# One ring order for the front of a transformer layer: modulation tiles moved into the p and q projections, value projections put among the value pages and the prompt attention

**Trace summary.** The page is one execution under the profiler, slowest core; times in us unless marked ns, Lnnn a source line. Parts: engine busy times, 40 slices in busy tenths (PEclk is TensorE's granted clock), DMA queues, the critical chain, the costliest instruction groups (busy, mean ns, idle before and its releaser), DMA issues.

```text
span 2210.0 us, 28195 instructions
## 1 busy us (share of the span) xinstructions
PE 2047.2 (93%) x11647; PEld 1358.6 (61%) x11647; DVE 1018.5 (46%) x1689; ACT 144.7 (7%) x346; POOL 421.7 (19%) x393
## 2 busy tenths in 40 slices
PE   5799999984998899999999999999999999999995
PEld 0266677752665477998989999997444433333333
DVE  0302000020002368767888847733777644444445
ACT  1100001020001200000001010000000000000001
POOL 0000232363000033222323311100111221111110
PEclk6899999997999899999999999999999999999998
DMA  9955697999563789999999999956999999999995
GB/s 390 421 213 228 237 379 314 387 353 378 211 240 159 321 347 402 421 421 420 416 421 420 420 386 395 401 209 247 370 380 378 365 422 422 421 421 421 421 421 200
DMA packets 123107, 784.66 MB, mean 355 GB/s; under 512 B 15408, under 2 KB 19632, under 8 KB 36480
## 3 DMA queue, kind: packets, MB, share of 16 engines
q1 hardware_dynamic: 67568, 447.37, 51.0%
q0 software_dynamic: 55440, 335.86, 37.3%
HBM read 777.90 MB, written 5.28 MB: 354 GB/s over the span
## 4 chain that ended last, share of the span: by engine, by line
PE 59%; DMA 32%; DVE 4%; POOL 2%; issue 2%; ACT 0%; SPq 0%; DVEq 0%; POOLq 0%; ACTq 0%
PE PS L677 22%; PE PS L973 17%; DMA ring<-peer_v,uidx 16%; DMA ring<-u_tiles 10%; PE PS L989 7%; DMA ring<-w_ada 4%; PE PS L951 3%; PE PS L603 3%; DVE big L1385 2%; POOL ring L361 2%; PE PS L992 2%; DMA ring<-cache_v,pg_i 1%; PE PS L703 1%; DMA ring<-cache_k,pg_i 1%; PE PS L898 1%
## 5 line engine op out<-in xcount | busy, mean ns | idle before, releaser
L973 PE MATMUL PS<-hT,ring 128*128 128x160 f32 x4096 | 578.9, 301 | 24.2 <-DMA ring<-u_tiles 24.1
L973 PEld LDWEIGHTS PS<-hT,ring 128*128 128x128 f32 x4096 | 559.2, 190 | 35.9 <-issue 35.6
L989 PE MATMUL PS<-ring,big 128*128 128x512 f32 x1024 | 471.7, 603 | 21.0 <-DMA ring<-peer_v 20.5
L1385 DVE SCALAR_TENSOR_TENSOR big<-ring,big 128x2048 f32<-128x2048 f32 x128 | 300.7, 2349 | 215.1 <-DMA ring<-peer_v,uidx 214.5
L677 PE MATMUL PS<-hT,ring 128*128 128x288 f32 x1536 | 381.8, 408 | 0.0
L989 PEld LDWEIGHTS PS<-ring,big 128*128 128x128 f32 x1024 | 184.2, 190 | 282.7 <-issue 197.3
L677 PEld LDWEIGHTS PS<-hT,ring 128*128 128x128 f32 x1536 | 289.0, 190 | 100.0 <-issue 23.0
L1374 DVE SCALAR_TENSOR_TENSOR ring<-ring,big 128x2048 f32<-128x2048 f32 x128 | 291.5, 2290 | 113.2 <-DMA ring<-peer_u,uidx 111.4
L384 POOL DMA_INDIRECT ring<-peer_u,uidx x128 | 173.3, 1354 | 713.8 <-DVE ring L1374 441.4
L384 POOL DMA_INDIRECT ring<-peer_v,uidx x128 | 124.6, 974 | 635.0 <-DVE big L1385 611.3
L992 PE MATMUL PS<-ring,big 128*32 128x512 f32 x1024 | 136.4, 605 | 0.0
(11 more groups left out here) (261 smaller groups left out, 1017.7 us busy)
## 6 DMA issues: line engine op xcount, KB each, us to landing
ring<-u_tiles SPq DMA_DIRECT2D x128, 1024.0 KB, 13.3
ring<-peer_v SPq DMA_DIRECT2D x128, 1024.0 KB, 14.9
ring<-w_ada SPq DMA_DIRECT2D x96, 1024.0 KB, 12.5
ring<-w_in SPq DMA_DIRECT2D x32, 1024.0 KB, 5.5
ring<-w_out SPq DMA_DIRECT2D x16, 1024.0 KB, 4.8
ring<-w_pq SPq DMA_DIRECT2D x16, 1024.0 KB, 9.0
xT<-x_t SPq DMA_DIRECT2D x1, 2304.0 KB, 26.9
kv_out<-big SPq DMA_DIRECT2D x1, 2304.0 KB, 11.1
```

The lines of the kernel that those rows point to most:

```text
L973: last = mm(PS[:, bank, 0:ND], ring[:, r, P * k:P * (k + 1)], hT[:, k, P:NT], start=(k == 0), stop=(k == KC - 1))
L989: mm(PS[:, j, :], W[:, n, 0:P], ring[:, r, 512 * j:512 * (j + 1)], start=(n == 0), stop=(n == KEYS - 1), skip_group_check=True)
L1385: v.scalar_tensor_tensor(h2n, ring[:, r, :], act[:, n:n + 1], h2n, ALU.mult, ALU.add).then_inc(used[r], 1)
```

**Timings so far.**

| | us |
|---|---|
| median of 3 runs | 2209.49 (2205.14 to 2209.78) |
| profiled execution, its own time | 2211.82 |
| its span, first to last instruction | 2210.0 |
| TensorE busy | 2047.2 (93%) |
| VectorE busy | 1018.5 (46%) |
| GpSimd busy | 421.7 (19%) |
| DMA | 784.66 MB, mean 355 GB/s |

**Computes.**

```python
ada = (silu(c) @ w_ada + b_ada)            # 9 rows x 6 pieces of 2048
sh1, sc1, gt1, sh2, sc2, gt2 = split(ada, 6)
h = rmsnorm(x, g_pre_mix) * (1 + sc1) + sh1
u = h @ w_in                               # q, k, v (8 heads x 128), forget gates, pool input p
att, pool = mixer(q, k, v, logf, p)        # prompt: causal over 256 tokens
                                           # sampled: 8 cached pages of 128 keys, and the new keys
m = concat(att, pool) @ w_out
x = x + gt1 * rmsnorm(m, g_post_mix)
h2 = rmsnorm(x, g_pre_ffn) * (1 + sc2) + sh2
f = peer(h2); x = x + gt2 * rmsnorm(f, g_post_ffn)
```

**Modification.** The phases go. `ring_order()` writes one list of all 208 tiles ahead of PEER; tile n lies in slot n % 8, whatever it is. Every loop of the front is unrolled, and `cstage` with its copies goes.

- *project*: three pieces of the modulation (2, 3, 4) with the 16 chunks of p and q, W A A A, and A A A A behind each fifth W. A piece is turned behind the next W, and kept by VectorE (`keep_ada`) in three new places.
- *keys*: eight times W K K K K, with two page steps. The pool map stands behind the fourth, the scores of the new keys behind the last.
- *values*: the eight value chunks one per head, with that head's prompt attention and 0 to 3 page steps (`PAGE_STEPS`). v is transposed head by head (`turn_v`), in PSUM banks 4 and 5 alternately. The product with the new values moves behind all pages (`sampled_new`): four matmuls of 128 rows and 512 columns in place of sixteen of 32 rows.
- *out*: O only. The first two chunks begin with the pool half of their contraction, ahead of the heads. `kv_out` is sent behind the fourth O's filling.
- *last*: piece 5, 16 A. Its first eight tiles are filled ahead of SP's wait for the last O, the others behind `sk_in`.

The two halves of sampled softmax are reduced together (`negmax_ready` is raised by 2), and the buffers `S_sb` and `PTs` lie elsewhere.

```diff
+PAGE_STEPS = (0, 2, 3, 3, 3, 3, 2, 0)
+Tile = namedtuple("Tile", "slot turn gather count")
+Peer = namedtuple("Peer", "gathers inc base used0")
+
+
+def ring_order():
+
+    chunks, tiles = list(range(24, 32)) + list(range(8)), []
+    for piece in range(2, 5):
+        for n in range(5):
+            tiles.append(("W", chunks.pop(0)))
+            tiles += [("A", piece * KC + m) for m in range(3 * n, KC if n == 4 else 3 * n + 3)]
+    project = tiles + [("W", chunks.pop(0))]
+    keys = [t for i in range(8) for t in [("W", 8 + i)] + [("K", 4 * i + m) for m in range(4)]]
+    values, page = [("W", 16)], 0
+    for h, pages in enumerate(PAGE_STEPS):
+        if h + 1 < HEADS:
+            values.append(("W", 17 + h))
+        values += [("V", m) for m in range(2 * page, 2 * (page + pages))]
+        page += pages
+    return {"first": [("A", n) for n in range(2 * KC)], "project": project, "keys": keys, "values": values,
+            "out": [("O", n) for n in range(KC)], "last": [("A", 5 * KC + n) for n in range(KC)]}
+
+
+ORDER = ring_order()
...
+            for kind, n in ORDER[part][start:end]:
+                if kind in tables:
+                    t = TILES[kind, n]
+                    sp.wait_ge(used[t.slot], t.turn + 1)
+                    sp.dma_start(ring[:, t.slot, :], tables[kind][n]).then_inc(landed[t.slot], 16)
+
...
+        stream("project", 0, 32)
...
+        stream("project", 32)
...
+        stream("keys", 0, 11)
...
+        stream("keys", 11)
+        stream("values")
+        stream("out", 0, 4)
+
+        for b in (4, 5):
+            sp.wait_ge(emptied[b], 1 + 4)
...
+        stream("out", 4)
+        stream("last", 0, 8)
+
+        used_tile(sp, ("O", KC - 1))
         sp.dma_start(skT, sk_in).then_inc(sk_ready, 16)
-        stream("ada5", lambda kind, n, i: w_ada[i * SLOTS + (5 * KC + n)])
+        stream("last", 8)
...
+        def gather_pages(kind, table):
+
+            for n in range(4 * PAGES):
+                t = TILES[kind, n]
+                pool.wait_ge(used[t.slot], t.turn + 1)
+                for m in range(2):
+                    pool.indirect_dma_start(
+                        out=ring[:, t.slot, 1024 * m:1024 * (m + 1)], out_offset=None, in_=table,
+                        in_offset=bass.IndirectOffsetOnAxis(ap=pg_rows[:, 2 * n + m:2 * n + m + 1], axis=0),
+                    ).then_inc(gathered[t.slot], 16)
+
...
+        projected = [n for kind, n in ORDER["project"] if kind == "W"]
+        for w, n in enumerate(projected):
+            keep_u(n, w % 4)
+            if w % 5 == 4:
+                keep_adanat(3 + w // 5)
+        for i in range(4):
+            keep_u(8 + i, i % 2)
 
         for n in range(8):
...
+        unit_exp(0)
+        unit_exp(1)
+
+        a.wait_ge(pool_sent, 16)
+        keep_u(16, 4)
+        keep_psT(0)
+        for h in range(HEADS):
+            keep_pT(h)
+            if h + 1 < HEADS:
+                unit_exp(2 * h + 2)
+                unit_exp(2 * h + 3)
+            if h == 0:
                 keep_psT(1)
-            if u >= 3 and u % 2 and (u - 3) // 2 < HEADS:
-                keep_pT((u - 3) // 2)
-            if u >= 5 and u % 2 and (u - 5) // 2 < HEADS:
-                keep_att((u - 5) // 2)
-            if u == 8:
+            if h + 1 < HEADS:
+                keep_u(17 + h, 4 + (h + 1) % 2)
+            if h == 3:
                 a.wait_ge(den_ready, 1)
                 keep_og(0)
-        keep_og(1)
...
+        def project(key, bank, src):
+
+            pe.wait_ge(emptied[bank], fills[bank] + 1)
+            fills[bank] += 1
+            landed_tile(pe, key)
+            r = TILES[key].slot
+            chunk(r, bank, src).then_inc(used[r], 1)
...
-                last.then_inc(new_done, 1)
-
+        w = 0
+        for kind, n in ORDER["project"]:
+            if kind == "A":
+                if n % KC == 0:
+                    pe.wait_ge(ada_kept, n // KC + 1)
+                    ada_edge(True)
+                ada_tile(n)
+                if n % KC == KC - 1:
+                    ada_edge(False)
+            else:
+                project(("W", n), w % 4, hT)
+                w += 1
+                if w >= 6 and w % 5 == 1:
+                    turn_ada(3 + w // 5 - 1)
+
+        for i in range(8):
+            project(("W", 8 + i), i % 2, hT)
+            pe.wait_ge(qz_ready, 1)
+
+            pe.wait_ge(k_kept, i + 1)
+            k_page(2 * i, 0)
+            k_page(2 * i + 1, 1)
+            if i == 3:
                 pe.wait_ge(pooled_ready, 1)
                 pe.wait_ge(wpool_ready, 16)
...
+        def turn_v(h):
+
+            bank = 4 + h % 2
+            pe.wait_ge(emptied[bank], fills[bank] + 1)
+            for t, rows in enumerate(TILE_ROWS):
+                last = nc.tensor.transpose(PS[0:rows, bank, P * t:P * t + P], uT[:, 16 + h, P * t:P * t + rows], ident)
             last.then_inc(vnT_done, 1)
 
 
...
+        def sampled_new(g):
+
+            for c in range(2):
+                last = mm(PS[:, (4, 6)[g] + c, :], PnT[:, g, :], vnat[0:32, 2, 512 * c:512 * (c + 1)],
+                          start=(g == 0), stop=True, skip_group_check=True)
+            last.then_inc(vnew_done, 1)
+
+
         scores(0)
         scores(1)
-        pe.wait_ge(vn_kept, 2)
-        pe.wait_ge(vn1_kept, 1)
-        pe.wait_ge(exp_ready, 4)
-        turn_sampled_p(1)
-        pe.wait_ge(psT_kept, 2)
-
-        pe.wait_ge(ada_kept, 5)
-        for u in range(UNITS):
-            turn_p(u)
-            if u + 2 < UNITS:
-                scores(u + 2)
-            if u % 2 and u >= 3:
-                attend((u - 3) // 2)
-            if u == 8:
-                pe.wait_ge(og_kept, 1)
-            sampled_page(u)
-        attend(HEADS - 1)
-
-
-        pe.wait_ge(att_kept, HEADS)
+        pe.wait_ge(k_kept, 9)
+        project(("W", 16), 4, hT)
+        pe.wait_ge(ada_kept, 6)
+        turn_sampled_p(0)
+        turn_v(0)
+        page = 0
+        for h in range(HEADS):
+            turn_p(2 * h)
+            turn_p(2 * h + 1)
+            if h + 1 < HEADS:
+                scores(2 * h + 2)
+                scores(2 * h + 3)
+            if h == 0:
+                turn_sampled_p(1)
+            if h + 1 < HEADS:
+                if h >= 1:
+                    pe.wait_ge(vn_kept, h)
+                project(("W", 17 + h), 4 + (h + 1) % 2, hT)
+            if h == 0:
+                pe.wait_ge(psT_kept, 2)
+            for _ in range(PAGE_STEPS[h]):
+                if page == PAGES:
+                    pe.wait_ge(og_kept, 1)
+                sampled_page(page)
+                page += 1
+            if h + 1 < HEADS:
+                turn_v(h + 1)
+            else:
+                pe.wait_ge(vn_kept, HEADS)
+                sampled_new(0)
+                sampled_new(1)
+            attend(h)
...
+        assert tuple(fills[0:4]) == OUT_FILLS
+
+        def out_opens(n):
+            landed_tile(pe, ("O", n))
+            pe.wait_ge(emptied[n % 4], fills[n % 4] + 1)
+            fills[n % 4] += 1
+
+        pool_then_heads = list(range(8, KC)) + list(range(8))
+
+        def out_part(n, part):
+
+            r = TILES["O", n].slot
+            for k in pool_then_heads[8 * part:8 * part + 8]:
+                last = mm(PS[:, n % 4, 0:NT], ring[:, r, P * k:P * (k + 1)], mixT[:, k, :],
+                          start=(k == 8), stop=(k == 7), skip_group_check=True)
+            if part:
+                last.then_inc(used[r], 1)
+
+        out_opens(0)
+        out_part(0, 0)
+
         pe.wait_ge(og_kept, 2)
+        pe.wait_ge(ognew_ready, 1)
         for h in range(HEADS):
             for g in range(2):
                 c0 = 256 * (h % 2) + P * g
-                last = nc.tensor.transpose(PS[:, h // 2, c0:c0 + P], Og[:, g, P * h:P * h + P], ident)
+                last = nc.tensor.transpose(PS[:, 4 + h // 2, c0:c0 + P], Og[:, g, P * h:P * h + P], ident)
         last.then_inc(oT_done, 1)
-
-
+        out_opens(1)
+        out_part(1, 0)
+
+        pe.wait_ge(att_kept, HEADS)
         pe.wait_ge(oT_kept, 1)
-        ada_edge(True)
-        assert tuple(fills[0:4]) == OUT_FILLS
-        four_and_four("out", mixT, 12)
-        ada_edge(False)
+        out_part(0, 1)
+        out_part(1, 1)
+        for n in range(2, KC):
+            out_opens(n)
+            out_part(n, 0)
+            out_part(n, 1)
         pe.wait_ge(sqsum_ready, 1)
...
+        keep_ada(3, 2)
         for b in range(4):
...
+        keep_ada(4, 3)
         for b in range(4):
...
+        keep_ada(5, 4)
+        dve.wait_ge(ada_kept, 6)
+        own(v.tensor_tensor(G1, G1, gain(1), ALU.mult))
+        own(v.scalar_tensor_tensor(A2, A2, 1.0, gain(2), ALU.add, ALU.mult))
+
+        for i in range(8):
+            used_tile(dve, ("K", 4 * i + 2))
+            used_tile(dve, ("K", 4 * i + 3))
+            at = work[:, 3384 + 256 * i:3640 + 256 * i].rearrange("p (a b) -> p a b", a=2)
```

(39 more changed lines are left out.)

369 lines of the change are left out of this document (117 added, 252 removed).

**Estimate beforehand.** TensorE-bound and DMA-bound stretches were taken to alternate instead of overlapping. Gains of 33.8 us to the output's end and 17.3 in the tail, 51.1, took 2211.8 to 2160.7; with run medians 2.3 lower, 2159 us, range 2145 to 2178.

**Outcome.** Faster: a run takes 1.5% less time than it did.

The changed kernel takes 2173.57 us in the median of four runs (2170.05 to 2180.91), the kernel before 2207.31 beside it. The ratio is 0.9846, 95% interval 0.9823 to 0.9868: 34 us faster, clear of noise. The profiled execution, at 2170.05 us, is the fastest of the four; against the profiled one of before it gains 41.8, but that one, at 2211.82, is slower than all four runs of the kernel before beside it (2202.29 to 2209.78). So 34 us is the gain, and 41.8 flatters it from both sides.

A forecast was written before the change was run, and what follows sets the result against it.

The forecast's parts named there:

- A: Whole kernel: the forecast itself, stalls up to 18 us and tail 12 to 18 earlier, 2148 to 2168; chance 0.68.
- B: Key and value gathers land later than now, at 12 us, and stop everything behind them in the ring: 2176; chance 0.17.
- Q behind it: Start of the query projection, forecast 32.3 us behind the last output chunk, where before it was 49.6.
- Projections: p and q with 48 modulation tiles: 178.7 us of TensorE, ending at 292.6, with DMA hidden.
- Unrolling gives nothing: TensorE's loops: a chunk and tile across a loop turn take 8.94 us, exactly their sum, so loops cost nothing.
- Keys: Key pages, pool map and new-key scores: 107.9 us of TensorE plus 4.5 of gather stalls, ending at 405.0.
- C: Every gather lands as the slowest two, 16.26 us for K and 28.75 for V: 2226, slower; chance 0.04.
- Values: Value chunks with prompt attention: sum 127.5 us, 1 of transpose wait, 4.5 of late gathers; 133, to 538.
- Output: 16 output chunks at 127.4 us, transposes 1.8, half a microsecond of waits, ending at 667.7.
- Tail: Last modulation piece: eight tiles ready early, so the query projection starts 17.3 us earlier relative to the last output chunk.
- E: In E+ times, the last output chunk's end; as rival, no stalls and the tail's clock up, 2140 to 2148, chance 0.09.
- D: Stages from the query projection on give the gain back by waiting for something that doesn't move: 2209; chance 0.02.

The follow-up runs named there:

- the kernel with half the columns: Changed kernel with every key and value gather fetching 512 of its 1024 columns in all 128 rows: 2141.60 us, ratio 0.9704 to the kernel before.
- both holds: Changed kernel with SP holding chunk tile W17 until the last key page is used and output tile O1 until the last value page is: 2158.79 us, ratio 0.9792.
- the late tail: Changed kernel with all sixteen tiles of the last modulation piece waiting for the last output chunk and sk_in: 2189.14 us, ratio 0.9919 to the kernel before.
- the hold at the keys: Changed kernel with only W17 held until the last key page is used: 2160.62 us, ratio 0.9781 to the kernel before.
- even pages: Changed kernel with two value pages in each of the eight heads instead of 0, 2, 3, 3, 3, 3, 2, 0: 2164.63 us, ratio 0.9805.

**Why the prediction was right, and where its size was off.**

Span against span, the forecast was 2158.9 and the profiled execution has 2168.3. The measured time lies in the range (2145 to 2178), nearer its slow end: by medians the gain is 34 us where 50 were forecast. It lies outside the forecast's own 2148 to 2168 (A) and nearest to B's 2176, and the sign that was to show B, waits of over 10 us for cache pages, is there: 9.3 and 11.1. The mechanism of the gain was right (two kinds of stretch were merged, and the tail shortened); that the number is in range owes something to the slow end borrowed from B, and something to terms that were too dear.

| step | forecast | measured |
|---|---|---|
| end of p and q, 48 modulation tiles | 292.6 | 291.7 |
| end of keys and scores of new keys | 405.0 | 412.2 |
| end of values | 538 | 551.4 |
| end of output | 667.7 | 677.5 |
| Q behind it | 32.3 | 34.5 |
| from Q to the end | 1459 | 1456.3 |

- **Projections** came out within a microsecond, each tile in a run at 0.86 and each turn hidden but for its 1.06. **Unrolling gives nothing**: right, by the experiment as well as by the row. What the Trainium skill, Runtime: NRT & Kernel Launch, Instruction fetch mechanics, says of taken branches did not cost these loops anything. It says so of branches whose target lies outside the window already fetched, and where these loops' targets lie no run shows, so the trace neither bears the rule out nor refutes it.
- **Keys: the step that failed.** "I take 4.5", with a fourth K tile that "lands 6.8 later". The waits were 9.3. Four of them, 3.4 together, are the debt as worked out. The largest, 5.88, is not in that account: it counted the tiles of a group and none of the next stage, whose W17 and W18 were already on the DMA engines (SP issued three tiles of `w_in` between 382.33 and 385.5, the last key gather was issued at 384.36). The last gather took 15.87 from issue to landing, and the median of the stage was 11.0, not 6.8. Holding W17 back brought the wait to 0.81. The prediction had such a border in its rows: it put the 28.75 us gather of before down to output tiles and `kv_out` in the same stretch (it says eight tiles; SP's timeline has six while that gather was in flight, three of them output tiles), used it against C, and gave the new borders no term.
- **A wait's price was taken as its length.** Behind the last key page's wait TensorE ran at half clock until 415, which added 1.7 in the page, 3.7 in the scores of new keys and 1.7 in the first scores of the prompt. No term stood for this. Part of it needs no wait: in the kernel with half the columns, nothing waits in the keys, and the scores behind two narrow key pages and the narrow new-key products still fall to half clock at about 397.
- **Values**: forecast 4.5 of waits, measured 11.1. The third pages' waits (2.86, 2.63, 1.05, 6.5 in all for the 4.5 taken) have the cause given: they go when no head has a third page. The 4.56 of the last page goes with the hold, so it has the same cause as in the keys, tiles for the next stage; the text had named `kv_out` as hidden. It is hidden from its own readers, and not from the last gathers. Without waits and slow pages the part takes 126.7 against 128.5 of the sum; `sampled_new` took 3.62 of 3.4.
- **Output** took 126.1 where 129.7 was forecast. Chunks without modulation tiles between them follow each other at 7.76 (31 halves, 15.5 chunks, in 120.3), not 7.96.
- **Tail**: the mechanism was right, 2.2 us off. The sum of squares was done at 702.0, E+24.5, where 23.2 was worked out. The last modulation tile was issued at 703.03, E+25.5 instead of 24.3, and landed 6.3 later, where about 6 was allowed; with the closing edge behind it TensorE was done at E+33.7. The rest is a wait of 0.73 for the first `w_pq` tile, which took 7.7 to land and had no term. By experiment the part is worth 14 to 15 us of the 17.3 forecast.
- **The rivals.** B came near in its condition (a median landing of 11.0 for keys where it took 12) and in its time, but not in its mechanism: with both holds the median is 10.9 and the waits for `cache_k` are 6.2, those for `cache_v` 6.0. The waits that the loops' own period makes are 3.4 + 6.5 = 9.9 in the changed kernel, what A allowed; the other 10.5 stand at the two borders between stages, which no rival named. C did not: no wait was over 5.9. D did not: all that was gained at Q is there at the end. E did not, but its first half was measured: without gather waits the profiled time is 2140.7, a span of 2138.9. The forecast without its 9 us of stalls would have been 2149.9, so the rest of the sum was 11 too dear (in that kernel behind Q 4.0, output 3.6, keys 3.1, projections 1.8, values 1.6, less 3.0 of the tail), and this hid part of what the stalls cost.

What stays open: why two of the four executions of the changed kernel took 7 to 11 us more than its profiled one. The half-columns kernel narrows it to gathers; the profiles of the late tail and of the hold at the keys show two places where a wait can be longer, and that of the even pages shows that the half clock behind a last page can last through `sampled_new` (7.19 us) where it ended before it in the changed kernel (3.70); of the changed kernel itself only its shortest executions were profiled.

**What to carry to other kernels.**

When two stages bound by different things are merged over one ring, the merge pays, but price the border too: a ring runs ahead into the next stage exactly while the last gathers of this one are due, and one wait in the queue that runs ahead (here two lines) can be worth a third of the whole gain. Spread the transfers so that each step asks less of DMA than the work beside it takes, and leave the last step the least. Where a wait stands before small matmuls, add the half-clock stretch behind it to its price.

**What the hardware showed that was not expected.**

- Gathers of 64 rows hold the DMA engines nearly as long as gathers of 128: 0.95 of engine time at 216 GB/s against 0.95 at 381 for all transfers (0.62 against 0.72 for the gathers), key gathers landing in 11.8 us against 11.0, and plain 1 MB tiles beside them in 13.8 against 9.3. Gathers of 128 rows with half the bytes in each take less: 0.71 for all transfers (0.42 for the gathers) at 250 GB/s, landing in 5.0.
- TensorE's granted clock fell to 1.2 GHz, half, after the 5.88 us wait (0.50 between 404 and 412). With even pages it stayed at 2.4 GHz through the first new-key product after a wait of 3.41, then fell in the second (3.06 us where the first took 1.97). And it fell with no wait at all behind two key pages and the narrow new-key products, in the kernel with half the columns (1.06 us for a group of the prompt's scores at 396.96 that takes 0.59 at full clock).
